# A weight splitter on GpSimd: the rounding copy becomes a multiply by ones, and the unrolled stream becomes loops

### What does this kernel compute?

```python
def reference(...):
    # layer 0: Mamba-2 mixer, then squared-ReLU MLP
    xbc, conv = causal_dwconv(xbc, buf, conv_w, conv_b)   # 24 tiles of 128 channels, 4 taps
    y, state = ssd_chunked(x, dt, a, b_in, c_in)          # prompt; ssd_scan_tokens for the samples
    hp = hp + rmsnorm(ssd_out(y, x, z, d, gate_norm, w_out))
    hp = hp + rmsnorm(squared_relu_mlp(rmsnorm(hp), w_up, w_down))
    # layer 1: shared k|v, differential attention over prompt and paged cache, then MLP
    k, v = shared_kv(hp, kv_norm, w_kv, pos)
    hp = hp + rmsnorm(diff_out(diff_attn_prompt(q, k, v, lam), ...))
    hp = hp + rmsnorm(squared_relu_mlp(rmsnorm(hp), w_up, w_down))
```

### Which lines change?

Two things, both in GpSimd's program.

1. The rounding of a block, a CAST of `raw` into `wH`, is done as a TENSOR_TENSOR instead: `raw` is seen as 8 pieces of 128 columns, and each piece is multiplied by the same 128x128 tile of ones (`cst[:, C_ONE]`, read again for each of the 8 pieces by a broadcast), with the same float32r result. Its waits and its semaphore stay.
2. `stream` no longer writes every split out. Blocks ahead of a multiple of four are still written out; whole groups of four become a loop with a register (`pool.Fori`) if there is more than one group; the rest is written out. The order and the number of the splits are the same, but in a loop the waits compare semaphores with values worked out from the register.

```diff
-            pool.tensor_copy(wH[:, d, :], raw[:, s, :]).then_inc(w_hi, 1)
+            pool.tensor_tensor(wH[:, d, :].rearrange("p (k n) -> p k n", k=8),
+                               raw[:, s, :].rearrange("p (k n) -> p k n", k=8),
+                               cst[:, C_ONE:C_ONE + 1, :].broadcast_to([P, 8, P]), ALU.mult).then_inc(w_hi, 1)
             pool.wait_ge(w_hi, i * RAW + (s + 1))
             pool.tensor_tensor(wL[:, d, :], raw[:, s, :], wH[:, d, :].bitcast(F32), ALU.subtract).then_inc(w_lo, 1)
         def stream(a, b):
 
+            while a < b and (a % RAW or a == 0 or b - a < RAW):
+                n = min(RAW, b) if a == 0 else 1
+                for j in range(n):
+                    split((a + j) // RAW, (a + j) % RAW, a == 0)
+                a += n
+            m = (b - a) // RAW
+            if m > 1:
+                with pool.Fori(a // RAW, a // RAW + m) as i:
+                    for s in range(RAW):
+                        split(i, s, False)
+                a += m * RAW
             for j in range(a, b):
-                split(j // RAW, j % RAW, j < RAW)
+                split(j // RAW, j % RAW, False)
```

### What did one profiled run look like?

One profiled execution on the slowest core, in us unless ns is written; L12 is line 12 of the kernel. 1 busy time (PEld: TensorE's weight loads), 2 busy tenths in 40 slices (PEclk: granted clock), 3 DMA queues, 4 the chain that ended last, 5 costly groups with the idle time before them and its releaser, 6 DMA issues.

```text
span 1826.5 us, 29365 instructions
## 1 busy us (share of the span) xinstructions
PE 1565.2 (86%) x11978; PEld 1471.0 (81%) x11978; DVE 1111.3 (61%) x1123; ACT 446.5 (24%) x1085; POOL 1018.4 (56%) x586
## 2 busy tenths in 40 slices
PE   6999707899679699999999699976679799999995
PEld 5999505698669699999999599953349699999995
DVE  6899707979972476105633835998874864026435
ACT  3222201266731222001200411134452321002100
POOL 4566605845365656666666555434415666566665
PEclk8999858999879799999999799988879799999997
DMA  9222990045523223333332123352212133233321
GB/s 149 81 90 72 5 7 8 12 163 186 194 69 90 60 71 91 93 92 93 92 93 92 58 81 116 132 181 93 70 47 81 47 92 93 92 92 90 93 83 47
DMA packets 93050, 159.43 MB, mean 87 GB/s; under 512 B 54178, under 2 KB 54562, under 8 KB 92706
## 3 DMA queue, kind: packets, MB, share of 16 engines
q1 hardware_dynamic: 92962, 158.25, 37.3%
HBM read 142.07 MB, written 16.16 MB: 87 GB/s over the span
## 4 chain that ended last, share of the span: by engine, by line
PE 59%; DVE 28%; issue 6%; another core or an unknown queue 3%; ACT 2%; DMA 1%; POOL 0%; SPq 0%; DVEq 0%; POOLq 0%; ACTq 0%
PE GP L479 18%; PE GP L481 18%; PE GP L480 18%; DVE cacc L1252 2%; DVE hT L1354 2%; DVE hs L1311 1%; DVE kq L1451 1%; DVE hc L1314 1%; DVE misc L1495 1%; DVE aL L1349 1%; DVE cacc L1250 1%; DVE decay L1271 1%; DVE probs L1512 1%; DVE yss L1315 1%
## 5 line engine op out<-in xcount | busy, mean ns | idle before, releaser
L479 PE MATMUL GP<-aH,wH 128*128 128x260 f32 x1920 | 555.9, 290 | 57.1 <-DVE aL L1349 34.7
L404 POOL TENSOR_TENSOR wL<-wraw,wH 128x1024 fp32r<-128x1024 f32 x216 | 560.4, 2595 | 17.4
L402 POOL CAST wH<-wraw 128x1024 fp32r<-128x1024 f32 x216 | 236.6, 1095 | 572.8 <-PE GP L481 562.6
L481 PE MATMUL GP<-aH,wL 128*128 128x260 f32 x1920 | 550.6, 287 | 0.0
L480 PE MATMUL GP<-aL,wH 128*128 128x260 f32 x1920 | 549.3, 286 | 0.0
L479 PE MATMUL GP<-hidH,wH 128*128 128x260 f32 x1536 | 439.6, 286 | 6.4 <-DVE hidL L1325 6.4
L481 PE MATMUL GP<-hidH,wL 128*128 128x260 f32 x1536 | 435.2, 283 | 0.0
L480 PE MATMUL GP<-hidL,wH 128*128 128x260 f32 x1536 | 434.1, 283 | 0.0
L479 PEld LDWEIGHTS GP<-aH,wH 128*128 128x128 f32 x1920 | 369.9, 193 | 63.5 <-issue 40.9
L480 PEld LDWEIGHTS GP<-aL,wH 128*128 128x128 f32 x1920 | 370.4, 193 | 0.2
L481 PEld LDWEIGHTS GP<-aH,wL 128*128 128x128 f32 x1920 | 370.0, 193 | 0.0
(11 more groups left out here) (252 smaller groups left out, 1933.0 us busy)
## 6 DMA issues: line engine op xcount, KB each, us to landing
wraw<-wblk SPq DMA_DIRECT2D x216, 512.0 KB, 3.6
hs<-ssm_in SPq DMA_DIRECT2D x16, 512.0 KB, 3.6
sssm<-hs SPq DMA_DIRECT2D x16, 512.0 KB, 2.6
ktile<-kcache SPq DMA_DIRECT2D x16, 512.0 KB, 3.8
vtile<-vcache SPq DMA_DIRECT2D x16, 512.0 KB, 4.3
hT<-x_t SPq DMA_DIRECT2D x4, 520.0 KB, 5.4
kt_out<-kT SPq DMA_DIRECT2D x1, 2080.0 KB, 7.9
vt_out<-vT SPq DMA_DIRECT2D x1, 2080.0 KB, 9.6
```

The lines of the kernel that those rows point to most:

```text
L402: pool.tensor_copy(wH[:, d, :], raw[:, s, :]).then_inc(w_hi, 1)
L404: pool.tensor_tensor(wL[:, d, :], raw[:, s, :], wH[:, d, :].bitcast(F32), ALU.subtract).then_inc(w_lo, 1)
L479: pe.matmul(out, lh, rh, start=first, stop=False)
L481: return pe.matmul(out, ll, rh, start=False, stop=last)
```

### How fast was the old version?

| | |
|---|---|
| median of 3 executions | 1829.03 us |
| the profiled execution | 1828.3 us, its span 1826.5 us |
| PE busy | 1565.2 us (86%) |
| DVE busy | 1111.3 us (61%) |
| GpSimd busy | 1018.4 us (56%) |
| ACT busy | 446.5 us (24%) |
| granted TensorE clock, mean | 0.922 |

### What happened to the run time?

Change in run time: +3.4%.

The changed kernel takes 1891.69 us (median of 3, 1889.4 to 1894.29) against 1829.03: ratio 1.0341, 95% interval 1.0321 to 1.0361. One of the three executions before was a slow one of 2961.75 us; it counts in the median and not in the ratio. It is 62.7 us slower; the forecast was 54 us slower than the median of before (1883, range 1848 to 1920). The profiled execution's span is 1891.5 us against 1826.5, 65.0 more, and the stages are compared on it.

What follows compares the result with a forecast made beforehand. It took PE to set the pace in quiet stages and VectorE, held by GpSimd, to be at or near the limit in four stages. Terms 21 + 17 + 9 + 4 + 4 + 2 + 1 - 3 = 55 on 1828.3 gave 1883 us, range 1848 to 1920.

Steps and rivals of the forecast that it cites:

- That VectorE pays, not GpSimd: Whole kernel: GpSimd's instructions hold VectorE's, so the longer multiply costs time wherever VectorE works without a pause.
- The multiply at 2.40: Every split: the multiply lasts 2.40 us (1.91 to 2.73), so each split grows by 1.36 us (0.87 to 1.69).
- The limit of 5.2 us for a split: PE's path: a split may last 5.2 us before PE feels it; quiet stages, at 4.88, pay nothing.
- the up stages: 64 blocks: `rsq` waits for the multiply, the subtraction ends at 5.2 us; 0.06 a block, +4 us (0 to 13).
- `xbc`: Convolution stage: VectorE's tile grows to up to 7.06 us; 22 splits give 29, less 8 idle: +21 us (10 to 30).
- `z`: `z` stage: 16 splits by 1.36 are 21.8 us, part falling where nothing is held: +17 us (9 to 22).
- Before `q`: Work ahead of `q`: 4 splits while VectorE is busy, the last hitting only the end: +4 us (2 to 6).
- `v`: `v` stage: tiles of 8.87 us, `kq` held by the CAST; 7 splits by 1.36: +9 us (4 to 11).
- rival (B): Not slower: the four stages do not wait for VectorE's chain; 0 to 8 us, 1832; chance 0.06.
- Start: Kernel start: longer products push the alternating TENSOR_SCALARs past GpSimd's next work: +2 us (0 to 3).
- Boundaries: Three stage boundaries: the last `acc` runs before the subtraction instead of after it, 1 us gained each: -3 (0 to -4).
- rival (D): `xbc`: PE less busy, clock falls to its 1.2 GHz level for five blocks: +22 us, 1905; chance 0.07.

Runs made afterwards that it cites:

- The four runs by stretch: Kernel before, splits written out, multiply only in `xbc`, `z`, `q`/`k`/`v`, or all others: ratios 1.0165, 1.0114, 1.0064, 1.0027.

### Why was the prediction right, and where its terms were off?

*That VectorE pays, not GpSimd, was right.* The four runs by stretch put 49 of some 62 us into `xbc` and `z` and 5 into 150 splits beside PE-bound work. The run with MEMSETs shows the mechanism: the same length without reading SBUF costs nothing.

*The multiply at 2.40* was right to 0.01 (median 2.396). The Trainium skill's figure (GPSIMD Engine Reference, section "Performance versus the Vector engine") gave an estimate of 2.25, 6% short. That one-input work is roughly line-rate, as the prediction has it, the Trainium skill says in the same page's section "Engine selection".

*The limit of 5.2 us for a split* held: in quiet stages splits of 4.86 us cost 0.03 a block at most, and in the up stages, where the forecast put them just at the limit, 52 of 64 last 5.2 us. There the two up stages that follow a boundary added 1.6 us each (blocks 58 to 73 and 154 to 169: 86.9 to 88.5 us), and in them lie the 12 splits that last longer, 5.3 to 5.8 us; the other two added nothing: 3.2 for the 4 forecast.

*`xbc`:* forecast 21, bounds 10 and 30; 25.5 in the traces (18.4 + 7.1) and 28.2 in the run, which has the start in it. Of the 29 us of 22 splits the forecast took 8 off for VectorE's idle time; only 3.5 were saved. The tile of 7.06 was measured as 7.01.

*`z`:* forecast 17, measured 20.0 and 20.9, near the upper bound 22: almost nothing fell where VectorE is not held.

*Before `q`:* forecast 4, measured 8.1, over the upper bound of 6. The step said that the fourth split hits only the end of VectorE's work. But three multiplies push that work back by some 4 us, so that the fourth split's multiply and its subtraction hold it too. PE's wait for VectorE's last `acc`, before and after:

```profile
PE WP L707 <- DVE acc L1374: 2.0, 1, 2.0
PE WP L720 <- DVE acc L1387: 9.4, 1, 9.4
```

It is 7.4 us longer. GpSimd's timeline after ends so, both instructions longer than the 2.40 that they need by themselves:

```profile
1105.70 2.65 POOL L402 TENSOR_TENSOR wH<-wraw,cst 128x1024 fp32r<-128x1024 f32 x1
1108.44 2.68 POOL L406 TENSOR_TENSOR wL<-wraw,wH 128x1024 fp32r<-128x1024 f32 x1
```

*`v`:* forecast 9, bounds 4 and 11; the run with the multiply there alone shows no cost at all. This is the step that failed. "A tile takes 8.87 us; the second `kq` is held by the CAST" took a hold for time on the path, where PE's work set the 8.87 us. VectorE was busy 60.29 of 63.00 us, but part of that was waiting, and PE was busy all 63.00, which rival (B) named for this stage. The misses of `xbc`, `z` and `q` (+4.5, +3, +4.1) and of `v` and the rest of `q` and `k` (4.6 for 9) are of opposite sign, which is how a sum of 55 came near 63: that part is luck. Of the 4.6, 2.9 lie in `k` (59.5 to 62.4 us between PE's first products of `k` and of `v`), which had no term; the rest is within what `v` and the attention vary by.

*Start:* forecast 2, 3.5 measured. *Boundaries:* forecast -3. From the last split of one stage to the first of the next (blocks 57 to 58, 153 to 154, and 215 to the end) it is 28.8 to 27.4, 28.4 to 27.3 and 30.7 to 28.8: -4.5 in all, with +1.4 at blocks 121 to 122. *`out`:* forecast 1, measured 1.7 (blocks 42 to 57, 89.9 to 91.6).

*The clock, rival (D):* the granted clock fell a little where PE waits: `xbc` 0.99 to 0.96, `z` 0.92 to 0.87. The traces bound what it cost in the windows of these two stages. Neighbouring starts of the two stages' weight products stand 0.12 us apart at full pace; those 0.20 to 0.27 apart rose from 3 to 57 in `xbc` and from 34 to 49 in `z`, which is 7 us at most. PE's pauses of over 0.3 us rose by 20 us in each of the two stages (10.6 to 30.8 and 22.0 to 42.4). So most of the cost there is waiting, not the clock. The five blocks at the lower level that (D) priced did not come.

*The loops:* taken as nothing; no cost showed.

### What carries over to other kernels?

Two engines that cannot use a path at the same time share their time: a longer instruction on the idle one is paid by the busy one, so price it where the busy one works without a pause and sets the pace (1.2 us here), and at next to nothing elsewhere (0.04). A busy share that contains holds is not a share of work; before it is taken for the limit, see whether another engine, here PE in `v`, fills the same stretch. And the cheapest way to ask whether length or access is the cause is a filler of the same length that does not touch what is in dispute.

### What did the runs show of the hardware that was not expected?

A GpSimd product of 128x1024 float32 lasts 1.90 us if one input is a single number per partition and 2.40 if it is 128 numbers read eight times. ScalarE rounds a 128x1024 block into float32r in 1.06 us, as fast as GpSimd's CAST (1.04). A copy of three columns on VectorE, 0.16 us by itself, was held 1.7 us by a CAST and a MEMSET that filled 1024 columns. And 1.4 us more of write-only work in each of GpSimd's 216 splits made the kernel 3.8 us faster (0.2%).
